# Expert weights in 4 MB transfers with runs of 32 KB, and gate/up columns taken in groups of four out of eight

## The diff under test

The 11 slots become five pairs of neighbours (32 KB per partition each) and one single slot. The first 44 units are loaded as before, 2 MB each, and so are the six of the last expert; the 142 between them come two at a time, as 4 MB transfers in which a partition's run is 32 KB in DRAM: four rows of gate/up, or eight of down. A pair is issued when both units that held its slots last have been used, and TensorE waits for the whole pair. The paired units use ten slots. Since partition p now holds rows 8p to 8p + 7 of down, unit 0 the first four and unit 1 the last four, the two column halves of gate/up are no longer columns 0 to 511 and 512 to 1023: the first half takes the first four of every eight columns, the second half the other four. So the moving operand of gate/up's matmuls, and of its bias, reads four elements of every eight. The order in which the first 11 slots are filled is kept, but other units lie in them. `bias` and `gfin` move to other addresses.

```diff
--- before.py
+++ after.py
@@ -58,8 +58,38 @@
 FRONT = 7 * 4
 
 
-SLOT_ORDER = (10, 4, 2, 3, 8, 5, 0, 7, 1, 9, 6)
-RING = len(SLOT_ORDER)
+LOAD_ORDER = (10, 4, 2, 3, 8, 5, 0, 7, 1, 9, 6)
+UNIT_SLOTS = (2, 3, 0, 1, 4, 5, 6, 7, 9, 10, 8)
+RING = len(UNIT_SLOTS)
+PAIRED_FROM, PAIRED_TO = 4 * RING, TOTAL - PER_EXPERT
+PAIRS = RING // 2
+
+
+def ring_plan():
+
+
+    last, count, transfers, slot_of, full = {}, [0] * RING, [], [], []
+    n = pair = 0
+    while n < TOTAL:
+        if n < PAIRED_FROM:
+            into = [UNIT_SLOTS[n % RING]]
+        else:
+            into = list(UNIT_SLOTS[2 * (pair % PAIRS):2 * (pair % PAIRS) + 2])
+            pair += 1
+        wide = PAIRED_FROM <= n < PAIRED_TO and (True or n % PER_EXPERT < GATE_UP)
+        for group in ([into] if wide else [[i] for i in into]):
+            first_used = max(last.get(i, -1) for i in group) + 1
+            count[group[0]] += 1
+            transfers.append((n, group, first_used))
+            for i in group:
+                last[i] = n
+                slot_of.append(i)
+                full.append((group[0], count[group[0]]))
+                n += 1
+    return transfers, slot_of, full, count
+
+
+TRANSFERS, SLOT_OF, FULL, SLOT_COUNT = ring_plan()
 HI_BUFS, LO_BUFS = 4, 4
 R_ORDER = {"w_v": (0, 1, 2, 3), "w_out": (0, 1, 2, 3), "w_o": (0, 2, 1, 3)}
 
@@ -108,7 +138,10 @@
             return nc.alloc_sbuf_tensor_at(name, shape, dt, offset=base + 4 * (int(kb * KB) + skip))
 
         ring = at("ring", 0, [P, FRONT_RING, CHUNK])
-        slots = [at(f"slot{i}", kb, [P, BIG]) for i, kb in enumerate((0, 16, 32, 48, 64, 80, 96, 112, 128, 176, 198))]
+        pair_slots = {i: at(f"pair{i}", kb, [P, 2 * BIG]) for i, kb in ((0, 0), (2, 32), (4, 64), (6, 96), (9, 176))}
+        single_slot = at("single", 128, [P, BIG])
+        slots = [single_slot[:] if i == 8 else pair_slots[i][:, 0:BIG] if i in pair_slots else pair_slots[i - 1][:, BIG:2 * BIG]
+                 for i in range(RING)]
 
         mn_hi, mn_lo = at("mn_hi", 64, [P, KC, SEQ], F32R), at("mn_lo", 72, [P, KC, SEQ], F32R)
         squares_out = at("squares_out", 88, [P, TC, D])
@@ -143,7 +176,7 @@
         sel = at("sel", 173, [P, TC, CAP])
         selg = [at(f"selg{i}", 173.5 + i, [P, TC, 2, CAP]) for i in range(2)]
         onehot = [at(f"onehot{i}", 175.5 + 0.125 * i, [PARTS * E, CAP], BF16) for i in range(2)]
-        bias = at("bias", 192, [PARTS * E, 3 * D], BF16)
+        bias = at("bias", 208, [PARTS * E, 3 * D], BF16)
         h_squares = at("h_squares", 0, [P, TC, D])
 
         ident = sb("ident", [P, P])
@@ -257,8 +290,9 @@
 
         def expert_chunk(eng, n):
 
-            eng.wait_ge(big_full[n % RING], 16 * (n // RING + 1))
-            return slots[SLOT_ORDER[n % RING]][:]
+            slot, count = FULL[n]
+            eng.wait_ge(big_full[slot], 16 * count)
+            return slots[SLOT_OF[n]][:]
 
 
         others = [n for n in A_USES if n[0] not in "uCvBkql"]
@@ -285,16 +319,17 @@
                 eng.wait_ge(halves_used, 2 * (first[use] + 4))
             return R_ORDER[use][i]
 
-        def expert_source(e, c):
+        def expert_source(e, c, wide=1):
 
             if c < GATE_UP:
                 rows_of = w_gate_up[0, bass.ds(e, 1), HALF * (c // 2):HALF * (c // 2 + 1), :].rearrange("o (p a) n -> p (o a) n", a=4)
-                return rows_of[:, 2 * (c % 2):2 * (c % 2 + 1), :].rearrange("p a n -> p (a n)")
-            half = w_down[0, bass.ds(e, 1), HALF * (c - GATE_UP):HALF * (c - GATE_UP + 1), :]
-            return half.rearrange("o (p r) n -> p (o r n)", r=4)
-
-        GFIN_AFTER = max(n for n in range(TOTAL) if n % RING == RING - 2)
-        gfin = at("gfin", {9: 176}[SLOT_ORDER[RING - 2]], [P, D])
+                return rows_of[:, 2 * (c % 2):2 * (c % 2 + wide), :].rearrange("p a n -> p (a n)")
+            rows_of = w_down[0, bass.ds(e, 1), :, :].rearrange("o (p r) n -> p (o r) n", r=8)
+            c -= GATE_UP
+            return rows_of[:, 4 * c:4 * (c + wide), :].rearrange("p r n -> p (r n)")
+
+        gfin = at("gfin", 128, [P, D])
+        assert UNIT_SLOTS[-1] == 8
 
         def load_most(eng):
 
@@ -317,6 +352,9 @@
 
         @block.sync
         def _(sp):
+            def load_unit(n):
+                sp.dma_start(slots[SLOT_OF[n]][:], expert_source(n // PER_EXPERT, n % PER_EXPERT)).then_inc(big_full[SLOT_OF[n]], 16)
+
             for c in range(TC):
                 sp.dma_start(mem_rows[:, c, :], mem[0, P * c:P * (c + 1), :]).then_inc(mem_in[c], 16)
             for q, (_, src) in enumerate(front):
@@ -331,7 +369,7 @@
                     sp.dma_start(gain_moe[:].rearrange("p (c a) -> p c a", c=2), g_moe[0].rearrange("(c p a) -> p c a", c=2, a=4)).then_inc(gain_in, 16)
                     sp.dma_start(bias_raw[:, 0:HALF], b_gate_up[0].rearrange("e (q n) -> (e q) n", q=4)).then_inc(raw_in, 16)
                     sp.dma_start(bias_raw[:, HALF:], b_down[0].rearrange("e (q n) -> (e q) n", q=4)).then_inc(raw_in, 16)
-                    sp.dma_start(slots[SLOT_ORDER[0]][:], expert_source(0, 0)).then_inc(big_full[0], 16)
+                    load_unit(UNIT_SLOTS.index(LOAD_ORDER[0]))
                 if q >= FRONT_RING:
                     sp.wait_ge(w_lo_ok, 2 * (q - FRONT_RING + 1))
                 if q == first["w_q"]:
@@ -348,8 +386,7 @@
                     dst, src = dst[:, 1:2, :], src[:, 1:2, :]
                 sp.dma_start(dst, src).then_inc(slot_full[q % FRONT_RING], 16)
 
-            for n in range(1, RING):
-                slot = SLOT_ORDER[n]
+            for slot in LOAD_ORDER[1:]:
                 if slot < 4:
                     last = max(q for q in range(FRONT) if q % FRONT_RING == 2 * slot + 1)
                     sp.wait_ge(w_lo_ok, 2 * (last + 1))
@@ -366,20 +403,24 @@
                     sp.wait_ge(halves_used, 2 * FRONT)
                 elif slot == 6:
                     sp.wait_ge(lg_full, TC)
-                sp.dma_start(slots[slot][:], expert_source(n // PER_EXPERT, n % PER_EXPERT)).then_inc(big_full[n], 16)
+                load_unit(UNIT_SLOTS.index(slot))
 
             most = load_most(sp)
-            for n in range(RING, TOTAL):
-                sp.wait_ge(chunks_used, n - RING + 1)
-                sp.dma_start(slots[SLOT_ORDER[n % RING]][:], expert_source(n // PER_EXPERT, n % PER_EXPERT)) \
-                    .then_inc(big_full[n % RING], 16)
-            sp.wait_ge(chunks_used, GFIN_AFTER + 1)
-            sp.dma_start(gfin[:], g_final.partition_broadcast(P)).then_inc(gfin_in, 16)
+            for n, into, used_up in TRANSFERS:
+                if n >= RING:
+                    sp.wait_ge(chunks_used, used_up)
+                    if len(into) == 1:
+                        load_unit(n)
+                    else:
+                        sp.dma_start(pair_slots[into[0]][:], expert_source(n // PER_EXPERT, n % PER_EXPERT, wide=2)) \
+                            .then_inc(big_full[into[0]], 16)
+                if n == TOTAL - 1:
+                    sp.dma_start(gfin[:], g_final.partition_broadcast(P)).then_inc(gfin_in, 16)
 
             def load_again(b, e, k):
                 sp.wait_ge(chunks_used, k * PER_EXPERT + TOTAL)
                 for c in range(PER_EXPERT):
-                    sp.dma_start(slots[SLOT_ORDER[c]][:], expert_source(e, c)).then_inc(big_full[c], 16)
+                    sp.dma_start(slots[UNIT_SLOTS[c]][:], expert_source(e, c)).then_inc(big_full[UNIT_SLOTS[c]], 16)
             more_rounds(sp, most, load_again)
             for c in range(TC):
                 for half in range(2):
@@ -736,12 +777,16 @@
                     mm = pe.transpose(ps[:, bank_t[0], j * P:(j + 1) * P], xg_sb[:].rearrange("s (p a) -> s a p", a=4)[:, j, :], ident[:])
                 mm.then_inc(xT_full, 1)
 
+            def columns_of(w, half):
+
+                return w.rearrange("k (p h q) -> k p h q", h=2, q=4)[:, :, half, :]
+
             def gate_up(s, par, wait_chunk, ahead=1, between=None):
                 pe.wait_ge(onehot_ok, s + ahead)
                 for bank in range(2):
                     for half in range(2):
                         pe.matmul(ps[CAP * half:CAP * (half + 1), bank, :], onehot[par][:],
-                                  bias[:, bank * D + half * HALF:bank * D + (half + 1) * HALF], start=True, stop=False,
+                                  columns_of(bias[:, bank * D:(bank + 1) * D], half), start=True, stop=False,
                                   skip_group_check=True)
                 pe.wait_ge(xT_ok, s + ahead)
                 for c in range(GATE_UP):
@@ -751,8 +796,8 @@
                         lhsT = xT[par][:, j * P + CAP * (c // 2):j * P + CAP * (c // 2 + 1)]
                         for bank in range(2):
                             for half in range(2):
-                                mm = pe.matmul(ps[CAP * half:CAP * (half + 1), bank, :], lhsT,
```

(7 more changed lines are left out.)

## What the kernel has to compute

```python
# per expert e, xb the rows routed to it, g their gates
gu = xb @ w_gate_up[e] + b_gate_up[e]            # w_gate_up[e]: 1024 x 2048
x_glu = jnp.minimum(gu[:, :D_FF], SWIGLU_LIMIT)  # D_FF = 1024
x_lin = jnp.clip(gu[:, D_FF:], -SWIGLU_LIMIT, SWIGLU_LIMIT)
act = (x_lin + 1) * (x_glu * jax.nn.sigmoid(SWIGLU_ALPHA * x_glu))
y = act @ w_down[e] + b_down[e]                  # w_down[e]: 1024 x 1024
acc = acc.at[tok].add((y.astype(jnp.float32) * g[:, None]).astype(acc.dtype))
```

## Baseline

| | before |
|---|---|
| time, median of 3 (lowest to highest) | 1128.85 us (1128.48 to 1129.29) |
| profiled execution: its own time / its span | 1128.38 us / 1126.6 us |
| PE busy (matmuls) | 1071.1 us, 95% |
| VectorE, ScalarE busy | 341.2 us, 193.1 us |
| bytes moved by DMA | 437.94 MB, mean 389 GB/s |
| granted TensorE clock, mean | 0.998 |

### One profiled run, no edit

How to read it: one execution, slowest core, us unless ns; L and a number is a source line. 1 busy time by engine, 2 the same in 40 slices (tenths; PEclk the granted TensorE clock), 3 DMA queues, 4 the chain that set the end, 5 groups by cost and what they waited for, 6 DMA issues and landing times.

```text
span 1126.6 us, 12882 instructions
## 1 busy us (share of the span) xinstructions
PE 1071.1 (95%) x5420; PEld 486.9 (43%) x5421; DVE 341.2 (30%) x606; ACT 193.1 (17%) x322; POOL 24.9 (2%) x57
## 2 busy tenths in 40 slices
PE   8999999999999999999999999999999999999995
PEld 6898998533333333333333333333333323333332
DVE  5566654322222222222222222222222221122223
ACT  6533543201111011000000000000000000000002
POOL 6200000000000000000000000000000000000000
PEclk9999999999999999999999999999999999999999
DMA  9966548799999999999999999999999999999994
GB/s 351 356 219 208 177 183 347 288 429 426 428 427 429 428 428 427 428 428 428 427 427 428 427 429 427 428 428 429 427 428 427 427 427 428 428 429 427 427 427 163
DMA packets 52151, 437.94 MB, mean 389 GB/s; under 512 B 5328, under 2 KB 23168, under 8 KB 27520
## 3 DMA queue, kind: packets, MB, share of 16 engines
q1 hardware_dynamic: 52000, 437.10, 93.5%
q10 hardware_dynamic: 96, 0.02, 0.0%
HBM read 435.47 MB, written 1.05 MB: 387 GB/s over the span
## 4 chain that ended last, share of the span: by engine, by line
PE 62%; DMA 25%; DVE 9%; ACT 2%; issue 1%; DVEq 0%; POOL 0%; POOLq 0%; ACTq 0%
PE ps L754 27%; DMA slot<-in_w_gate_up 25%; PE ps L788 15%; PE ps L495 6%; PE ps L552 5%; PE ps L799 3%; PE ps L772 2%; DVE lin L1363 2%; DVE glu L1366 2%; DVE glu L1359 2%; DVE lin L1360 1%; ACT sig L843 1%; PE ps L518 1%; PE ps L743 1%; PE ps L472 1%
## 5 line engine op out<-in xcount | busy, mean ns | idle before, releaser
L754 PE MATMUL ps<-slot,xT 128*64 128x512 f32 x2048 | 456.9, 595 | 17.1 <-DMA slot<-in_w_gate_up 16.2
L754 PEld LDWEIGHTS ps<-slot,xT 128*64 128x64 f32 x2048 | 142.0, 136 | 310.3 <-issue 266.4
L788 PE MATMUL ps<-slot,sig 128*64 128x512 f32 x1024 | 226.8, 595 | 6.5 <-ACT sig L843 6.5
L1372 DVE TENSOR_TENSOR n_rows<-ps,n_rows 128x1024 f32<-128x1024 f32 x62 | 73.0, 1220 | 355.5 <-PE ps L799 355.5
L788 PEld LDWEIGHTS ps<-slot,sig 128*64 128x64 f32 x1024 | 70.7, 137 | 140.6 <-issue 127.9
L1011 ACT ACTIVATE sig<-glu 128x512 f32<-128x512 f32 x32 | 20.2, 630 | 546.2 <-DVE glu L1359 546.2
L1359 DVE TENSOR_SCALAR glu<-ps 128x512 f32<-128x512 f32 x32 | 22.1, 692 | 275.9 <-PE ps L754 275.9
L1109 DVE TENSOR_TENSOR w_lo<-ring,w_hi 128x1024 fp32r<-128x1024 f32 x56 | 68.5, 1232 | 62.5 <-ACT w_hi L843 61.4
L843 ACT ACTIVATE xg_sb<-ps 128x512 f32<-128x512 f32 x65 | 38.8, 597 | 243.2 <-PE ps L788 230.0
L843 ACT ACTIVATE w_hi<-ring 128x1024 fp32r<-128x1024 f32 x56 | 58.6, 1060 | 59.2 <-PE ps L495 32.1
L799 PE MATMUL ps<-xg_sb,g_sb 64*128 64x512 f32 x256 | 63.6, 615 | 0.7 <-ACT xg_sb L843 0.7
(11 more groups left out here) (194 smaller groups left out, 701.2 us busy)
## 6 DMA issues: line engine op xcount, KB each, us to landing
slot<-in_w_gate_up SPq DMA_DIRECT2D x128, 2048.0 KB, 36.3
slot<-in_w_down SPq DMA_DIRECT2D x64, 2048.0 KB, 37.3
ring<-in_w_in SPq DMA_DIRECT2D x8, 1024.0 KB, 13.1
ring<-in_w_out SPq DMA_DIRECT2D x4, 1024.0 KB, 11.9
ring<-in_w_k SPq DMA_DIRECT2D x4, 1024.0 KB, 5.5
ring<-in_w_q SPq DMA_DIRECT2D x4, 1024.0 KB, 5.8
ring<-in_w_o SPq DMA_DIRECT2D x4, 1024.0 KB, 5.0
ring<-in_w_v SPq DMA_DIRECT2D x3, 1024.0 KB, 11.9
```

The costliest lines, as they stand in the source:

```text
L754: mm = pe.matmul(ps[CAP * half:CAP * (half + 1), bank, :], lhsT, w[:, a * CHUNK + bank * D + half * HALF:a * CHUNK + bank * D + (half + 1) ...
L788: mm = pe.matmul(ps[CAP * half:CAP * (half + 1), bank_y, :], lhsT, w[:, r * D + half * HALF:r * D + (half + 1) * HALF], start=False, stop= ...
L1372: dve.tensor_tensor(acc[:, t, :].rearrange("p (a n) -> p a n", a=2), ps[:, b:b + 2, :], before[:, t, :].rearrange("p (a n) -> p a n", a=2) ...
```

## Forecast, written ahead of the run

TensorE was taken to bound the first part and the weight stream the last. From 1128.85 us, 8 off for fewer runs and 2.5 back for coarser waits gave 1123 us, range 1116 to 1131.5.

## On the chip

| | before | after |
|---|---|---|
| median (lowest to highest) | 1128.85 us (1128.39 to 1129.98, 7 runs) | 1125.16 us (1124.53 to 1126.30, 7 runs) |
| profiled execution / span | 1128.38 / 1126.6 us | 1124.81 / 1123.0 us |

What follows compares the result with a forecast made beforehand.

Steps and rivals of the forecast that it cites:

- the price of a run: Weight stream: about 20 ns a packet beside its bytes; 568 runs fewer on each engine give 11 us, taken as 8.
- The coarser waits: Gate/up: TensorE waits for 4 MB instead of 2, so compute moves behind the landing; charged 2.5 us.
- The column groups: Gate/up matmuls: reading groups of 16 bytes was expected to leave their 595 ns unchanged.
- The bounds: TensorE bounds the first part, the weight stream the last; a faster stream gives back 16 us of waits at most.
- The rival forecast: Weight stream stays at 428 GB/s and only coarser waits remain, giving 1131.5 us; slower was given 0.15.

## Afterwards

### Why the prediction was right, with two terms too large

The forecast was 1123 us, in a range of 1116 to 1131.5, against 1128.85 before: 8 us off the stream of weights for having half as many runs, 2.5 us back because TensorE would wait for two units at once (the sum, 1123.35, was put down as 1123). It came to 3.7 us faster, 1125.16 us. Both terms were real and both too large, by 2.3 and 0.5 us, so the errors cancelled in part. The range also held the time before the change, so that the measured time lies in it says little; what bears the forecast out is that each term was found by itself.

**The main cause is the length of the runs.** A run is a stretch of bytes that lie together in DRAM and go to one partition as one packet. Doubling it from 16 to 32 KB for 142 of the 192 units took the stream from 716.0 to 710.3 us over the 146 units that end with the last gate/up unit. Transfers of 4 MB with runs of 16 KB left it at 716.0 us and the kernel at 1130.25 us; transfers of 2 MB with runs of 32 KB, to even and to odd partitions in turn, had it at 710.4 us and the kernel at 1124.93 us. So the size and the number of the transfers, which changed with the runs, are no part of the gain that shows. What a run costs beside its bytes is seen in the single packets: two of 16 KB take 2 x 613 = 1226 ns by their median, one of 32 KB 1215 ns, 11 ns less. Of 142 x 128 runs half are saved, 568 on each of 16 engines, and 568 x 11 ns = 6.2 us, beside the 5.7 us by which the stream became shorter, which is 10 ns for each. The medians are rough: the means from 400 to 1050 us, 616.0 and 1218.2 ns, give 14 ns. No run separates the price of the packet from that of the jump to another place in DRAM.

**The step that was mis-sized is the price of a run.** It was put at about 20 ns, from totals: the queue's busy time shared out over large and small packets, a straight line through two averages. Discounted to 8 us it was still above the 5.7 measured. Two things made the line's price of a packet too high. The runs of 16 KB were put at 612 ns, from the stream's rate, but average 619 in the records of before (those of the front stage 673), and the difference was charged to the small packets: with 619 ns and the 59.8 ns that the small ones average, the line gives 13 ns and not 20.7. And the small packets of the front stage are often held up (the 4 KB packets average 174 ns with a median of 159, the longest 1096): with medians for both sizes it gives 8 ns. Two sizes alone would have done: 613 - 159 = 454 ns for 12288 bytes more, so 151 ns for 4096 bytes, and 159 - 151 = 8 ns are left for the packet; 568 of them are 4.5 us. By medians the estimate comes out a little low, nearer to the 5.7 than the 8 that was taken.

**The coarser waits were rightly seen, and a little over-priced.** TensorE before the change waited for the last unit of gate/up in each expert, with 16 matmuls (3.65 us) behind the landing. With pairs it waits for the second pair, with 32 behind it. By the last expert it has caught up some of that, but it begins the last gate/up unit 2.0 us after it landed: -5.7 + 2.0 = -3.7 us, the measured change. The waits were charged at 2.5 us on the assumption that TensorE catches up about 1 us an expert; it went from 3.65 us behind to 2.0 in one expert, about 1.7 us. With the last two experts in single units, so that TensorE has two experts to catch up and not one, the matmuls began at the landing and the kernel took 1123.77 us, though its stream was 0.4 us longer. Coarser waits with the stream as slow as it was (each pair sent as two transfers of 2 MB with runs of 16 KB, the new slots and column groups kept) made the kernel 1.3 us slower than before (1130.22 against 1128.91 us, ratio 1.0011, 1.0002 to 1.0020).

**The column groups cost nothing, as forecast.** The matmul takes 595 ns in the profiles before and after, and two kernels with runs of 16 KB, one with groups of four and one with whole halves, took 1130.22 and 1130.25 us. By the Trainium skill, SBUF — State Buffer, in the section "Door 1: The DMA port swizzle", consecutive accesses to the same line of 16 bytes run at full bandwidth, and a line is four float32. The trace agrees: groups of four out of eight are read at the same 595 ns. Groups of fewer elements were not tried.

**The bounds held too.** That the stream limits only the last part was right: from 400 to 700 us TensorE waits for no weights in either trace and is equally busy, 293.1 us. TensorE's waits for weights, 16.2 us before, are a ceiling for what a faster stream can give. 13.1 us of them are still there, since the stream at 431 GB/s is still slower than TensorE: an expert takes 29.13 us of it, of which 0.62 and 0.45 us are waiting. The rival forecast, a stream that stays at 428 GB/s with only the coarser waits added (1131.5 us), is what the two kernels with runs of 16 KB did, at 1130.2 us.

### What to carry to other kernels

Where the DMA engines are always busy and transfers are queued ahead, as here, longer runs gave something (16 to 32 KB, 0.8% of the stream) and larger transfers (2 to 4 MB) nothing. What a longer run is worth is better read from single packets of different sizes than from totals over a mixed load: here 10 to 14 ns for each run saved. A coarser hand-over moves compute behind the landing; it costs in the end by what the consumer can't catch up, so the last groups should be small (1.4 us here for one more expert in single units). When a transfer is split by partitions, how it is split matters: halves by partition range took the stream from 431 to 212 GB/s, even and odd partitions cost nothing.

### What the runs showed of the hardware

- Transfers to 64 neighbouring partitions ran at half the rate, though the transfer to the other 64 was queued right behind each: packets of 32 KB took 2484 ns instead of 1215, and the kernel 1845.9 us instead of 1125. With every second partition they took 1214 ns. By the Trainium skill, SBUF — State Buffer, section "Door 1: The DMA port swizzle", partitions 0 to 63 lie on only 8 of 16 ports, and which of the two halves of the ports is reached is set by the partition's number being under 64 or not; the two runs agree with that, 212 GB/s in halves (600 to 800 us) and 428 to 436 in turn (the slices from 365 us up to the last two).
- TensorE's granted clock in that slow run was 0.76 from 600 to 800 us, between its two levels of 1.2 and 2.4 GHz, while it was busy for 56% of that time; in the profiled executions of the other kernels it was busy for 95% of the span or more and had 0.996 or more.
- Each of the 71 transfers that are gone took 16 packets of 4 bytes with it, 1136 in all. They take 9 ns each by their median, 0.6 us in all on each engine, and no run shows a gain from leaving them out (1130.25 us without them, 1130.22 with).
